# Routing of a mixture of experts: the first group's positions from ranks alone, and constant products in TensorE's waits

## The edit

In `moe_vec`, the positions for the first group are worked out from the ranks and the fixed first slots of the experts only; a token whose rank is 32 or more gets a position beyond every slot of the first group. The two experts' rows are handled as one operand (`e12`, `tab`) instead of two. The number of groups and the list of further blocks come after the first selection, and the exact positions of tokens in further blocks after the first gathering's copies. In `moe_pe`, 9 products of constants with 512 columns are put before the wait for the sums and 4 after the counts; their result is not used. The product that makes the list of experts moves between the two halves of the first gathering. The small scratch tiles are laid out anew.

```diff
@@ -149,6 +149,7 @@
     return at, n
 
 ARENA = 12288
+WARM = CONST_AT["levels"][0]
 
 
 class Semaphores:
@@ -433,17 +434,20 @@
         r8 = [take(800 + 24 * i, [3, 8]) for i in range(10)]
         r1 = [arena[:, 1044 + 4 * i:1047 + 4 * i] for i in range(12)]
         e1, e2, msel, rsel, ta, tb = [take(1100 + 192 * i, [3, NE]) for i in range(6)]
+        e12 = take(1100, [2, 3, NE])
+        tab = take(1868, [2, 3, NE])
+        rank6, slot6, over6, extra6 = [arena[:, 3280 + 6 * i:3286 + 6 * i].rearrange("p (a t) -> p a t", a=2) for i in range(4)]
         sums = take(1100 + 192 * 2, [5, NE])
         thr = take(2252, [NE, 8])
         nextra, xend, xstart, first_slot, extra_slot = [arena[:, 2764 + 64 * i:2828 + 64 * i] for i in range(5)]
-        dg = arena[:, 3084:3148]
+        dg = arena[:, 8800:8864]
         endcol = arena[:, 3148:3149]
         cmpe = arena[:, 3152:3184]
         eid = arena[:, 3184:3280].bitcast(I32)
-        ng = arena[:, 3280:3281].bitcast(I32)
-        pos = arena[:, 3292:3298]
-        cmpk = arena[:, 3300:3308]
-        ngf = arena[:, 3308:3309]
+        ng = arena[:, 3150:3151].bitcast(I32)
+        pos = arena[:, 3304:3310]
+        cmpk = arena[:, 3140:3148]
+        ngf = arena[:, 3149:3150]
         oh1, onehot = take(3312, [3, P]), take(3696, [3, P])
         xgT = take(4400, [KD, P])
         sl = arena[:, 5424:5680]
@@ -1050,6 +1054,7 @@
             settle()
             h2_rstd(dve, 2 * i + 1, r)
             iota = cst("iota")
+            v_.tensor_scalar(first_slot, iota[:, 0:NE], float(BLK), None, ALU.mult)
             iota8 = iota[:, 0:8].unsqueeze(1).to_broadcast([P, 3, 8])
 
             def b8(v):
@@ -1064,6 +1069,16 @@
                 v_.tensor_reduce(least, cand, AX.X, ALU.min)
                 settle()
                 v_.tensor_tensor(dst, cand, b8(least), ALU.is_equal)
+
+            def first_selection():
+
+                for t in range(3):
+                    v_.tensor_scalar(oh1[:, t, :], iota, pos[:, t:t + 1], None, ALU.is_equal)
+                settle()
+                for t in range(3):
+                    last = v_.scalar_tensor_tensor(onehot[:, t, :], iota, pos[:, 3 + t:4 + t], oh1[:, t, :],
+                                                   ALU.is_equal, ALU.add)
+                last.then_inc(M[i].onehot_ready, 1)
 
             dve.wait_ge(M[i].pe_step, 1)
             for t in range(3):
@@ -1105,6 +1120,10 @@
             settle()
             v_.tensor_tensor(sums[:, 4, :], sums[:, 3, :], msel[:, 2, :], ALU.add).then_inc(M[i].vec_step, 1)
 
+            v_.tensor_tensor(tab, e12, first_slot.unsqueeze(1).unsqueeze(1).to_broadcast([P, 2, 3, NE]), ALU.mult)
+            settle()
+            v_.tensor_reduce(slot6, tab, AX.X, ALU.add)
+
             dve.wait_ge(M[i].act_step, 2)
             v_.tensor_reduce(r1[6], r8[2], AX.X, ALU.add)
             v_.tensor_scalar(r1[7], r1[4], 1.0, None, ALU.add)
@@ -1115,7 +1134,18 @@
             settle()
             v_.tensor_tensor(wgt[1], wgt[0], r1[4], ALU.mult)
 
+            rank = PS[:, 6, 0:192].rearrange("p (t e) -> p t e", t=3).unsqueeze(1).to_broadcast([P, 2, 3, NE])
             dve.wait_ge(M[i].pe_step, 2)
+            v_.tensor_tensor(tab, e12, rank, ALU.mult)
+            settle()
+            v_.tensor_reduce(rank6, tab, AX.X, ALU.add)
+            settle()
+            v_.tensor_scalar(over6, rank6, float(BLK), float(BLK * MAX_BLOCKS), ALU.is_ge, ALU.mult)
+            v_.tensor_tensor(pos.rearrange("p (a t) -> p a t", a=2), rank6, slot6, ALU.add)
+            settle()
+            v_.tensor_tensor(pos.rearrange("p (a t) -> p a t", a=2), pos.rearrange("p (a t) -> p a t", a=2), over6, ALU.add)
+            settle()
+            first_selection()
             cnt = PS[:, 6, 192:256]
             v_.tensor_tensor(thr, cnt.unsqueeze(2).to_broadcast([P, NE, 8]),
                              cst("block_starts").unsqueeze(1).to_broadcast([P, NE, 8]), ALU.is_gt)
@@ -1123,49 +1153,25 @@
             v_.tensor_reduce(nextra, thr, AX.X, ALU.add)
             settle()
             v_.tensor_tensor_scan(xend, cst("ones")[:, 0:NE], nextra, 0.0, ALU.mult, ALU.add)
-            v_.tensor_scalar(first_slot, iota[:, 0:NE], float(BLK), None, ALU.mult)
-            settle()
-            v_.tensor_tensor(xstart, xend, nextra, ALU.subtract)
+            settle()
             v_.tensor_tensor(dg, xend, ident[:, 0:NE], ALU.mult)
             v_.tensor_scalar(cmpk, iota[:, 0:8], float(GROUP), xend[:, NE - 1:NE], ALU.mult, ALU.is_lt)
-            v_.tensor_scalar(ta, PS[:, 6, 0:192].rearrange("p (t e) -> p t e", t=3), float(BLK), None, ALU.is_ge)
-            settle()
-            v_.scalar_tensor_tensor(extra_slot, xstart, float(BLK), first_slot, ALU.mult, ALU.subtract)
+            settle()
             v_.tensor_reduce(endcol, dg, AX.X, ALU.add)
             v_.tensor_reduce(ngf, cmpk, AX.X, ALU.add)
             settle()
-            v_.tensor_scalar(extra_slot, extra_slot, float(BLK * (NE - 1)), None, ALU.add)
+            v_.tensor_scalar(cmpe[0:NE, :], iota[0:NE, 0:32], endcol[0:NE, :], None, ALU.is_ge).then_inc(M[i].vec_step, 1)
             v_.tensor_scalar(ngf, ngf, float(NE // GROUP), None, ALU.add)
-
-            v_.tensor_tensor(rsel, PS[:, 6, 0:192].rearrange("p (t e) -> p t e", t=3),
-                             first_slot.unsqueeze(1).to_broadcast([P, 3, NE]), ALU.add)
-            settle()
-            v_.tensor_scalar(cmpe[0:NE, :], iota[0:NE, 0:32], endcol[0:NE, :], None, ALU.is_ge).then_inc(M[i].vec_step, 1)
+            v_.tensor_copy(eid[:, 0:NE], iota[:, 0:NE])
+            settle()
             v_.tensor_copy(ng, ngf)
-            v_.tensor_copy(eid[:, 0:NE], iota[:, 0:NE])
-            v_.tensor_tensor(ta, ta, extra_slot.unsqueeze(1).to_broadcast([P, 3, NE]), ALU.mult)
-            settle()
-            v_.tensor_tensor(rsel, rsel, ta, ALU.add)
-            settle()
-            v_.tensor_tensor(ta, e1, rsel, ALU.mult)
-            v_.tensor_tensor(tb, e2, rsel, ALU.mult)
-            settle()
-            v_.tensor_reduce(pos[:, 0:3], ta, AX.X, ALU.add)
-            v_.tensor_reduce(pos[:, 3:6], tb, AX.X, ALU.add)
-            settle()
-
-            def selection(first=False):
-
-                if not first:
-                    v_.tensor_scalar(pos, pos, -float(P), None, ALU.add)
-                settle()
-                for t in range(3):
-                    v_.tensor_scalar(oh1[:, t, :], iota, pos[:, t:t + 1], None, ALU.is_equal)
-                settle()
-                for t in range(3):
-                    last = v_.scalar_tensor_tensor(onehot[:, t, :], iota, pos[:, 3 + t:4 + t], oh1[:, t, :],
-                                                   ALU.is_equal, ALU.add)
-                last.then_inc(M[i].onehot_ready, 1)
+            v_.tensor_tensor(xstart, xend, nextra, ALU.subtract)
+
+            def selection():
+
+                v_.tensor_scalar(pos, pos, -float(P), None, ALU.add)
+                settle()
+                first_selection()
 
             def weights():
 
@@ -1180,25 +1186,39 @@
                     w = META if t == 2 else P
                     dve.wait_ge(M[i].combined, 3 * g + t + 1)
                     v_.tensor_tensor(tile2(h[0:w, t, :]), tile2(h[0:w, t, :]), PS[0:w, 6:8, :], ALU.add).then_inc(M[i].added, 1)
-            def gathered(n):
-
-                for half in range(2):
+            def gathered(n, only=None):
+
+                for half in range(2) if only is None else (only,):
                     ks = slice(HALF * half, HALF * half + HALF)
                     dve.wait_ge(M[i].selected, 2 * n + half + 1)
                     v_.tensor_tensor(xgT[:, ks], PS[:, half, :].rearrange("p (k w) -> p k w", w=P),
                                      gk[:, ks].unsqueeze(2).to_broadcast([P, HALF, P]), ALU.mult).then_inc(M[i].xgT_ready, 1)
 
-            selection(first=True)
+            gathered(0, 0)
+            dve.wait_ge(M[i].pe_step, 3)
+            v_.tensor_scalar(eid[:, NE:NE + 32], PS[:, 7, 0:32], float(NE - 1), None, ALU.min).then_inc(M[i].routed, 1)
+            gathered(0, 1)
             v_.memset(ysb, 0.0)
             v_.memset(weightsT, 0.0)
             settle()
-            dve.wait_ge(M[i].pe_step, 3)
-            v_.tensor_scalar(eid[:, NE:NE + 32], PS[:, 7, 0:32], float(NE - 1), None, ALU.min).then_inc(M[i].routed, 1)
+            dve.sem_inc(M[i].hidden, 1)
+            dve.sem_inc(M[i].added, 1)
+            v_.scalar_tensor_tensor(extra_slot, xstart, float(BLK), first_slot, ALU.mult, ALU.subtract)
+            settle()
+            v_.tensor_scalar(extra_slot, extra_slot, float(BLK * (NE - 1)), None, ALU.add)
+            settle()
+            v_.tensor_tensor(tab, e12, extra_slot.unsqueeze(1).unsqueeze(1).to_broadcast([P, 2, 3, NE]), ALU.mult)
+            v_.tensor_scalar(over6, rank6, float(BLK), None, ALU.is_ge)
+            settle()
+            v_.tensor_reduce(extra6, tab, AX.X, ALU.add)
```

(23 more changed lines are left out.)

## The computation

```python
def hier_moe(hn, w_grp, w_exp, w_gate, w_up, w_down):
    ...
    grp = jnp.argmax(g_logits, axis=-1)                    # one of 8 groups
    top_p, top_i = lax.top_k(jax.nn.softmax(e_in, axis=-1), TOP_K_IN_GROUP)   # 2 of its 8 experts
    gate = p_g * top_p / jnp.sum(top_p, axis=-1, keepdims=True)
    expert = grp[:, None] * EXPERTS_PER_GROUP + top_i      # of 64 experts
    ...
    counts = jax.ops.segment_sum(jnp.ones((a,), jnp.int32), e_a, num_segments=N_EXPERTS)
    ...                                                    # tokens sorted into blocks, one expert each
    def expert_block(args):
        xb, e = args
        hh = jax.nn.silu(xb @ w_gate[e]) * (xb @ w_up[e])  # 1024 -> 256
        return hh @ w_down[e]                              # 256 -> 1024
    ...
    y = jnp.zeros((n + 1, d), ys.dtype).at[slot_tok].add(ys * slot_w[:, None])[:n]
```

## Where the time went without the edit

| | before |
|---|---|
| median of 3 runs | 2708.03 us |
| the profiled execution: time, span | 2710.96 us, 2709.2 us |
| mean granted TensorE clock | 0.948 |
| PE (TensorE matmul) busy | 2473.2 us, 91% |
| DVE (VectorE) busy | 696.0 us, 26% |
| ACT (ScalarE) busy | 374.4 us, 14% |
| chain that ended last: expert weights' DMA | 24% of the span |

### Its profile

One profiled execution on the slowest core, in us unless ns is written; L12 is line 12 of the kernel. 1 busy time (PEld: TensorE's weight loads), 2 busy tenths in 40 slices (PEclk: granted clock), 3 DMA queues, 4 the chain that ended last, 5 costly groups with the idle time before them and its releaser, 6 DMA issues.

```text
span 2709.2 us, 30151 instructions
## 1 busy us (share of the span) xinstructions
PE 2473.2 (91%) x11468; PEld 1496.4 (55%) x11468; DVE 696.0 (26%) x1591; ACT 374.4 (14%) x838; POOL 37.1 (1%) x58
## 2 busy tenths in 40 slices
PE   7999999997999999999897988898879879889887
PEld 5776557774777656776574444344345544334433
DVE  1112621112111451111223333322322133332332
ACT  2001230003000231001102111110113121111111
POOL 0000000000000000000000000000000000000000
PEclk9999999998999999999897999999988679999999
DMA  8442444425443334443504899999740059999996
GB/s 302 140 159 89 140 140 140 139 100 174 172 154 125 124 125 140 140 140 128 182 32 186 362 422 422 422 422 422 316 175 1 8 213 408 422 422 422 422 422 258
DMA packets 206439, 618.43 MB, mean 228 GB/s; under 512 B 14957, under 2 KB 122166, under 8 KB 156966
## 3 DMA queue, kind: packets, MB, share of 16 engines
q1 hardware_dynamic: 200038, 610.89, 58.3%
q0 software_dynamic: 1600, 5.06, 0.5%
q10 hardware_dynamic: 4736, 1.59, 0.2%
HBM read 616.45 MB, written 1.05 MB: 228 GB/s over the span
## 4 chain that ended last, share of the span: by engine, by line
PE 44%; issue 25%; DMA 24%; DVE 3%; SPq 2%; ACT 1%; POOL 1%; DVEq 0%; ACTq 0%; POOLq 0%
DMA ring<-expert_parts 24%; PE PS L2077 11%; PE PS L1314 6%; PE PS L2087 5%; PE PS L1240 3%; PE PS L2162 2%; PE PS L1286 2%; PE PS L872 2%; SPq L775 2%; PE PS L2144 1%; PE PS L1264 1%; PE PS L605 1%; PE PS L1303 1%; PE PS L552 1%; PE PS L2186 1%
## 5 line engine op out<-in xcount | busy, mean ns | idle before, releaser
L2077 PE MATMUL PS<-xT,ring 128*128 128x256 f32 x2816 | 627.4, 381 | 11.7 <-DVE xT L1714 9.9
L2077 PEld LDWEIGHTS PS<-xT,ring 128*128 128x128 f32 x2816 | 537.9, 191 | 120.8 <-issue 49.2
L1314 PE MATMUL PS<-ring,arena 128*32 128x512 f32 x2048 | 268.5, 673 | 80.3 <-DMA ring<-expert_parts 80.3
L2087 PE MATMUL PS<-ring,arena 128*128 128x512 f32 x704 | 316.1, 592 | 0.0
L1286 PE MATMUL PS<-arena,xn 128*128 128x128 f32 (+1 forms) x1632 | 297.9, 313 | 7.0 <-DVE arena L1166 7.0
L1286 PEld LDWEIGHTS PS<-arena,xn 128*128 128x128 f32 (+1 forms) x1632 | 236.3, 195 | 98.6 <-issue 44.5
L1735 DVE TENSOR_TENSOR arena<-PS,rb 128x256 f32<-128x256 f32 x88 | 37.4, 425 | 726.3 <-PE PS L2077 725.6
L1314 PEld LDWEIGHTS PS<-ring,arena 128*32 128x32 f32 x2048 | 76.4, 122 | 264.0 <-issue 264.0
L2087 PEld LDWEIGHTS PS<-ring,arena 128*128 128x128 f32 x704 | 133.4, 190 | 132.9 <-issue 126.7
L1303 PE MATMUL PS<-arena 128*128 128x512 f32 (+1 forms) x404 | 196.7, 610 | 2.6 <-ACT arena L1000 2.6
L1182 DVE TENSOR_TENSOR h<-h,PS 128x1024 f32<-128x1024 f32 (+1 forms) x96 | 116.6, 1215 | 289.7 <-PE PS L1303 289.7
(11 more groups left out here) (356 smaller groups left out, 1759.7 us busy)
## 6 DMA issues: line engine op xcount, KB each, us to landing
ring<-expert_parts SPq DMA_DIRECT2D x384, 1024.0 KB, 15.4
ring<-ffn_gate_up SPq DMA_DIRECT2D x88, 1024.0 KB, 7.6
ring<-ffn_down SPq DMA_DIRECT2D x44, 1024.0 KB, 9.8
ring<-w_in SPq DMA_DIRECT2D x16, 768.0 KB, 5.3
ring<-conv_w_in SPq DMA_DIRECT2D x12, 1024.0 KB, 12.1
ring<-w_out_rows SPq DMA_DIRECT2D x8, 768.0 KB, 6.3
ring<-ple_gate SPq DMA_DIRECT2D x8, 768.0 KB, 5.6
rows<-norm_gains POOLq DMA_DIRECT2D x8, 512.0 KB, 8.5
```

The costliest lines, as they stand in the source:

```text
L1314: last = mm(PS[BLK * j:BLK * (j + 1), 2, :], lhsT=xgT[:, k, j * BLK:(j + 1) * BLK], rhs=gu[j][:, k, :], start=k == 0, stop=k == KD - 1)
L2077: last = mm(PS[:, 4 + local % 4, s * 256:(s + 1) * 256], lhsT=w[:, s, k, j * P:(j + 1) * P], rhs=xT[:, k, META:T2], start=k == 0, stop=k = ...
L2087: return mm(PS[:, 2 * t + n, :], lhsT=hid[:, j, t * P:(t + 1) * P], rhs=w[:, j, n * 512:(n + 1) * 512], start=first, stop=final, skip_grou ...
```

## A guess before measuring

It took the kernel to be bound there by a chain from VectorE's positions through TensorE's gathering and first multiplication, which frees the weight buffers; 3.9 + 6.3 + 1.8 = 12.0 us per routing, 24 in all, gave 2684 us, range 2680 to 2692.

## Timing with the edit

Change in run time: -0.47%.

The kernel after the change takes 2694.64 us (median of 6 runs, 2693.69 to 2701.14), the one before beside it 2708.45 us: ratio 0.9953, interval 0.9941 to 0.9965. That is 13.8 us less. I had forecast 24 us less (2684, range 2680 to 2692), so the time lies outside the range. One execution of the experiments was in the slow state (2933.97 us, in the kernel with 6.0 us of delay) and is left out of that kernel's median and ratio.

What follows compares the result with a forecast made beforehand.

Steps and rivals of the forecast that it cites:

- VectorE reaches the selection 3.9 us earlier: Routing, ranks to last selection matrix: 4.0 us estimated where it was 8.16; 4.1 us gained, less 0.2 for new work ahead.
- The clock stays at full through the routing, the gathering takes 8.3 us and the first products 6.9: TensorE's waits filled by constant products: gathering gains 6.7 us less 0.4 for the count product, first group's products 1.8.
- the 12.0 of the sum: Forecast gain per routing in us: 3.9 from VectorE, 6.3 from the gathering, 1.8 from the first group's products.
- The extra blocks' arithmetic, moved behind the gathering, ends about 1 us before it is needed: VectorE after the first gathering: some 2.2 us of moved arithmetic was to finish about 1 us before it is needed.
- What the first group gains reaches the end: Later groups, paced by loads: the first group's gain should reach the kernel's end, once per routing, 24 us in all.
- the disaster in the first wait: TensorE's wait before the counts: clock falls anyway, constant products take twice as long, counts held up by 7 us.
- The other side of the forecast: Both routings: clock falls anyway, counts held up 7 us, gathering 5, about 2719 us; slower by over 0.2% given chance 0.02.

## Review

### Why the prediction was wrong

It was right that the kernel gets faster and right about the chain up to the first group's products, and wrong about what comes behind them: 13.8 us less in all where it said 24, outside its range of 2680 to 2692 us.

- Main cause of the measured outcome. The chain from the logits to the first group's multiplication is shorter and runs at full clock: the clock averaged 0.55 from 1456 to 1490 us before and is 1.00 after; the first gathering takes 8.74 us for 15.03. In the profiles the routing (from the last logits products to the first group's down products) is 11.2 us shorter in the first layer and 12.0 in the second. The larger part comes from the constant products: with them alone (17 in each routing, VectorE's old order) the routings were 9.2 and 9.7 us shorter and the kernel took 2693.91 us, ratio 0.9933 where the whole change has 0.9953, with intervals that overlap; with VectorE's new order alone they were 4.1 and 5.0 us shorter and the kernel took 2704.56 us. Against the gains of the whole change stands a new wait of 1.26 and 1.42 us in its routings, and the clock that sometimes falls behind it: with the arithmetic moved ahead, so that the wait is gone, the kernel took 2686.25 us, 24.3 us below the kernel before, where the change lies 13.8 below.
- VectorE reaches the selection 3.9 us earlier: right. From the end of the count products to the last selection matrix it takes 4.1 us where it took 8.2, and the gathering starts 4.9 us earlier against the logits (19.6 us behind them, 24.4 before). The products that make the counts also run at full clock now (1.2 us for 2.1), which the prediction had left out.
- The clock stays at full through the routing, the gathering takes 8.3 us and the first products 6.9: held up to the end of the first products: 8.74 us for the gathering with the count product in it, and 7.08 for the products. Up to there 12.8 and 13.7 us are gained, more than the 12.0 of the sum. The Trainium skill, in TensorE: Matmul & The Clock Gate, section What's actually happening, says that the clock is throttled by default and activity releases it; the traces agree, with 0.50 at the end of and behind TensorE's waits of 8.46 and 3.48 us before and 1.00 where constant products fill them.
- The extra blocks' arithmetic, moved behind the gathering, ends about 1 us before it is needed: this is the step that failed. It ends too late: what VectorE does behind the arithmetic is done 1.2 us after TensorE is ready for it. The arithmetic took 2.4 us, near the 2.2 that was forecast. Behind it stand 1.19 us without work, in which the program reads the group count and enters the loop, and 4.2 us of weights and selection. The prediction gave no term for either, so which of them it had too small stays open; the 4.2 us could be read from the trace of the kernel before. There all this was ready 5.5 us ahead of TensorE, so none of it showed as a wait.
- What the first group gains reaches the end: most of it did once the wait was gone, with routings 12.8 and 13.7 us shorter and medians 24.3 us apart. With the wait it did not. The prediction gave a fall of the clock only as the disaster in the first wait, not as a risk behind a new short one. In four of ten changed routings (one of five in the first layer, three of five in the second) the clock went to 0.50 some 1.3 to 2.6 us behind the end of the new wait; such a routing took 55.1 to 56.8 us where the others took 52. In the one of 56.8 us the DMA engines were then idle (share 0.10 and 0.00 in 8 us, for 0.50 and 0.70 where the clock held). In none of twelve routings without that wait did the clock fall at this place. That the wait brings the fall is so far a matter of these counts, not of a mechanism that a trace shows. The Trainium skill, TensorE: Matmul & The Clock Gate, section A second HAM failure mode: psum-queue depth-cycling, tells of a bf16 kernel in which short and frequent idle times between groups of matmuls make the clock swing; these traces resemble it in the fall behind a short idle time (1.26 us, then 0.50), but here it is a single one.
- How much of the shortfall this is. Of the 24 us forecast 10.2 are missing in the medians, though in the change's own trace the two routings are 23.3 us shorter with the waits in them. The waits themselves are 2.7 us of the two routings, and falls of 3 to 4.7 us in four routings of ten add some 3 us on average, 6 in all. The kernel without the wait gained 8.4 us in medians (10.6 by the two ratios, and about 5 to 16 us by their intervals, an estimate). The 2 to 5 us between are not shown in any trace. They may be scatter: the stretch from the second routing's first down products to the end, for one, lies between 460.0 and 464.0 us in the eleven traces.
- The other side of the forecast did not come: the clock held in the filled waits. Its figure of about 2719 us does not follow from its terms either; counts held up by 7 us and the gathering by 5, twice, make 24 us, that is 2732.
- A story that fell. In the first pair of traces the attention stage between the routings is 8.6 us longer after the change (128.2 us for 119.5, at a mean clock of 0.65 for 0.71), and the clock falls in it some 21 us earlier in the span. With a pause of about 9 us that puts attention at half clock in both kernels and makes it equally long in both (136.8 and 136.9 us), the medians differed by 16.9 us, 3 more than without the pauses, where 9 to 11 more were expected. And the kernel without the wait reached its 24 us with an attention of 128.1 us. The one 119.5 us was a sample, not the rule: every other trace without the pause had over 124 us, the delay taken off where one was put in. One of them decides the matter: the kernel that is changed in the second routing only does the same work as the kernel before until attention has ended, and its attention took 128.1 us (2019.67 to 2147.77). One profile of each kernel would have made a false cause look proven.

### What to carry to other kernels

When work is moved off a chain, add up what stands on the other engine up to its next deadline, the reading of registers and the entry of a loop with it, and put the moved work into the idle time ahead of its neighbours, not behind them: here 2.4 us of arithmetic in the wrong place cost about 8 us of 24 in the medians, 6 of which the traces show. A short wait on TensorE can cost more than its length: here the clock fell behind it in four of ten. And where stages of the same code differ by several us between traces, look for a loss in several traces of each kernel, and test it by removing it.

### What the runs showed of the hardware

- The same code, run in the same order, takes different times because the granted clock changes at other moments: from the start to the logits of the first routing, where TensorE's work is the same in all kernels, the traces have 1447.1 to 1454.3 us (mean clock 0.99 in the shortest, 0.98 in the longest), the same attention stage took 119.5 us at a mean of 0.71 and 128.2 at 0.65, and executions of the unchanged kernel lie between 2702.9 and 2717.4 us. The Trainium skill, TensorE: Matmul & The Clock Gate, section What's actually happening, says that the window in which the chip watches TensorE's activity runs free and does not start over with the kernel. The spread would fit that; no run here shows the window itself.
- Constant products whose results nobody uses held the clock at 1.00 through waits in which it had been at 0.50: 13 of them per routing take 11.5 us of a TensorE that had nothing to do. 17 of them per routing, which also fill the old order's longer wait, by themselves made the kernel before 0.67% faster.
- The fall behind a wait of 1.3 to 1.4 us is not certain: four times of ten, with the same instructions on each side, against none of twelve without the wait. The clock did not fall in the wait but 1.3 to 2.6 us behind its end, and stayed at 0.50 for 7 to 10 us. Its price was not the matmuls alone (6.60 us for 4.29) but the DMA engines that then stood still (share 0.10 and 0.00 from 1504 to 1512 us, for 0.50 and 0.70 where the clock held).
